# Attention probabilities of the second blocks: divided by their sum as rows ahead of the transposition, instead of scaling the finished values

## The chip, the core and the metric

The kernel runs on one core of one Trainium2 chip. The metric is device time of one execution in microseconds (us); lower is better. Engines are named as in the profile: PE (TensorE matmul), PEld (its weight loads), DVE (VectorE), ACT (ScalarE), POOL (GpSimd), SP (SyncE, which issues the weight transfers).

## What is computed

A program of two stacks on 256 tokens of width 1024, all in float32. First come two layers of a first block (stages b0 and b1). Then come two layers of a second block (stages d0 and d1), each followed by its experts (e00 to e03 and e10 to e13). The change touches only the attention of the second block, which the reference gives as

```
def attend(q, k, v, mask, sink):
    s = jnp.einsum('bqkgd,bskd->bkgqs', q, k, preferred_element_type=jnp.float32) * (HEAD_DIM ** -0.5)
    if mask is not None:
        s = jnp.where(mask, s, NEG_INF)
    if sink is not None:
        sk = jnp.broadcast_to(sink.astype(jnp.float32)[None, :, :, None, None], s.shape[:-1] + (1,))
        p = jax.nn.softmax(jnp.concatenate([s, sk], axis=-1), axis=-1)[..., :-1]
    else:
        p = jax.nn.softmax(s, axis=-1)
    return jnp.einsum('bkgqs,bskd->bqkgd', p.astype(v.dtype), v)
```

There are two branches of it: branch a (8 heads, no mask, no sink) and branch b (8 heads, a window mask and a sink). In d0 the latent tokens attend to latent and context keys (512 columns) and the context tokens to themselves (256 columns); in d1 only the latent tokens are left (512 columns).

## The kernel before, in words

**Units, pairs and steps.** A unit is one head and one block of 128 queries: its scores are a tile of 128 x 512 (or 128 x 256 for the context stream). Four units (two heads, two query blocks) make a pair, and a pair is one step. d0 has 16 steps: 0 to 3 are branch a with 512 columns, 4 to 7 branch a with 256, 8 to 11 branch b with 512, 12 to 15 branch b with 256. d1 has 8 steps, 0 to 3 of branch a and 4 to 7 of branch b, all with 512 columns. That makes 24 steps and 96 units: 64 of 512 columns and 32 of 256.

**One unit.** PE makes the scores (job `sa`/`sb`, line 995). DVE takes their maximum (L1826; in branch b a mask addition L1825 goes ahead and a minimum L1829 follows). ACT takes the exponential into the row tile `pr2` (L1436) and leaves the row's sum in one column of `sums`. PE transposes the row in pieces of 128 (job `turna`/`turnb`, L999, recorded at L679), ACT copies the transposed pieces out of the bank (L1428). When four units are there, PE makes the values (job `vala`/`valb`, L1010).

**The normalization of before.** Once per step DVE takes the reciprocals of four sums (L1836; in branch b the sink is added first, L1835) into `parts`. Behind the values PE makes four small products that spread those reciprocals over 64 partitions (L1015, with `parts` broadcast against the identity). ACT copies the values out (L1441), and DVE multiplies them with the spread reciprocals in the bank (L1841), which frees the bank.

**Order.** Every engine runs its own list of instructions in order; semaphores join them. One list of jobs, made by `dense_jobs`, is walked by PE, ACT and DVE alike, and each does its part of a job at that place. The next step's scores are issued inside this step (`ahead`), and other products are put into the step as cover (`front`) or behind its values (`back`):

```
        b, p = "ab"[step // n], step % n
        turns = [("turn" + b, 4 * p + i) for i in range(4)]
        ahead = [("s" + "ab"[(step + 1) // n], (4 * p + 4 + i) % (4 * n)) for i in range(4)] if step + 1 < 2 * n else []
        out += turns[:2] + ahead[:2] + front + turns[2:] + ahead[2:] if front else turns + ahead
        out += [("val" + b, p)] + back
```

`front` is a projection of queries (`qb`) or of a gate (16 matmul records, 512 columns wide in d0, 256 in d1). d0's steps 0 to 2 have no front. `back` is, by step:

- d0: step 0 a rotation (`swap`), 3 the norm of a query tile (`ss`), 4 to 6 a `swap` and an `ss`, 7 a `swap`, 8 to 15 one product of the branch (`bra`), at the end also a gate. d0's step 0 comes behind a `swap` and an `ss`.
- d1: steps 0 to 2 a `swap` and an `ss`, 3 `swap`, `ss`, a gate and a `swap`, 4 to 7 `bra`, a gate, `bra`. d1's step 0 too comes behind a `swap` and an `ss`.

On DVE a `swap` is three products in `turn_tile` (L1790, L1791, L1793). An `ss` is a mean (L1808), then three steps on ACT (L1275 to L1277), then two more on DVE (L1583, L1584) and a scaling (L1813); DVE stands at the wait for ACT meanwhile. A `bra` is `merge` (L1969) and then `modulate` (L1558), which multiplies rows of a streamed weight chunk with the condition row: two of 128 x 1024 per `bra` in d0, one in d1.

The weights come through a ring of six slots (L626), issued by SP as PE or DVE gives slots back.

Of the kernel before, what the change touches and what calls it, by code (L numbers as in the profile page):

```python
# [21 lines left out]
ALU = mybir.AluOpType  # L22
# [3 lines left out]
P = 128  # L26
T = 256
# [79 lines left out]
def pairs(layer):  # L107

    return [(s, p) for s in range(2 if layer == 0 else 1) for p in range(HB // 2)]
# [313 lines left out]
def two_stacks(nc, weights, held, const, par1, par2, c_rows, x_cols, positions, out, per):  # L423
    ctx = ExitStack()
    with ctx:
# [145 lines left out]
        def blocks_of(places):  # L571

            out = []
            for a in places:
                if len(a.shape) == 3:
                    out += [a[:, k:k + 2] for k in range(0, a.shape[1], 2)]
                else:
# [5 lines left out]
                 "softplus_ready", "lat_ready", "q_scaled", "k_scaled", "sb_ready", "q_ready", "k_ready", "top_ready",  # L583
                 "probs_ready", "probs_normed", "merged_ready", "conv_ready", "gate_ready", "hid_ready", "c_ready", "product_done",
                 "angle_ready", "rows_ready", "picked_ready", "egate_ready", "logits_ready", "affinities_ready",
                 "parts_ready", "values_ready", "first_gate")
        (raw_ready, next_raw, gain_ready, up_ready, matrix_ready, shift_ready, picks_ready, one_ready, angles_done, logits_copied, sq_ready, tile_squared, sum_ready, next_sum, norm_log, root_ready, h_scaled, h_ready, act_step, dve_step, log_ready, softplus_ready,
         lat_ready, q_scaled, k_scaled, sb_ready, q_ready, k_ready, top_ready, probs_ready, probs_normed,
         merged_ready, conv_ready, gate_ready, hid_ready, c_ready, product_done, angle_ready, rows_ready, picked_ready,
         egate_ready, logits_ready, affinities_ready, parts_ready, values_ready, first_gate) = [book.semaphore(n) for n in names]  # L590
        c_in, const_in, par_in, x_in, second_in, pos_in, out_done = [ctx.enter_context(nc.semaphore(n)) for n in (
            "c_in", "const_in", "par_in", "x_in", "second_in", "pos_in", "out_done")]
        front_in = [ctx.enter_context(nc.semaphore(f"front{n}_in")) for n in range(4)]
# [79 lines left out]
        def _(pe):  # L673
# [265 lines left out]
            def dense(layer):  # L939
# [7 lines left out]
                for job, i in dense_jobs(layer):  # L947
                    b = job[-1]
                    n = "ab".find(b)
                    if job == "kk":  # L950
                        from_h("kk", i, kv, 2 * i, 2 * T, (2 if layer else 1) if i == 0 else 0)
                    elif job == "vv":
                        bank = R.bank("vv", i)
                        groups = []
                        for j in range(2):
                            tok = 2 * i + j
                            rhs = [ring[:, kv % SLOTS, k * 512:(k + 1) * 512].rearrange("p (a c n) -> p a c n", a=2, c=2)[:, :, 1]
                                   for k in range(KT)]
                            groups.append((bank[:, j * 256:(j + 1) * 256].rearrange("p (a n) -> p a n", a=2),
                                           [(h[:, k, tok * P:(tok + 1) * P], rhs[k]) for k in range(KT)]))  # L960
                        product("vv", i, groups)
                        if i == (1 if layer else 0):
                            used.append(kv)
                    elif job in ("qa", "qb"):
                        c = R.chunk(job)
                        if i == 0:
                            pe.wait_ge(*R.loaded(c))
                        from_h(job, i, c, i, nt)
                        if i == 3:
                            used.append(c)  # L970
                    elif job == "ss":

                        pe.wait_ge(*R.evac(*NORMED[i]))
                        w = 2 * T if i < 2 else nt
                        product("ss", i, [(R.bank("ss", i)[:, 0:w], [(block64, sq2[:, i % 4, 0:w])])])
                    elif job == "swap":
                        pe.wait_ge(*(k_scaled if i < 2 else q_scaled).take())
                        product("swap", i, [(R.bank("swap", i)[:, 0:T], [(swap32, raw2[i][:, 0:T])])])
                    elif job == "khalf":
                        pe.wait_ge(*k_ready.take())  # L980
                        product("khalf", i, [(R.bank("khalf", i)[:, :], [(swap64, kf2[:, i])])])
                    elif job in ("gatea", "gateb"):
                        gate(b, i, nt)
                    elif job == "bra":
                        branch("a", i, nt)
                    elif job in ("sa", "sb"):
                        s, hd, qt = unit(layer, i)
                        half, kv_head = hd % 2, hd // 4
                        if i == 0 and b == "a":
                            pe.wait_ge(*R.evac("khalf", 1))  # L990
                        if s == 0 and i % 4 == 0:
                            pe.wait_ge(*q_ready.take())
                        k = (kf2 if half == kv_head else kg2)[64 * half:64 * half + 64, n, s * T:2 * T]
                        q = (qf2, qb2)[n][64 * half:64 * half + 64, hd // 2, s * T + qt * P:s * T + (qt + 1) * P]
                        product(job, i, [(R.bank(job, i)[:, 0:2 * T - s * T], [(q, k)])])
                    elif job in ("turna", "turnb"):
                        s, hd, qt = unit(layer, i)
                        pe.wait_ge(*R.evac("s" + b, i))
                        turned(job, i, [(R.bank(job, i)[:, k * P:(k + 1) * P], pr2[:, i % 4, k * P:(k + 1) * P])  # L999
                                        for k in range(4 - 2 * s)])  # L1000
                    else:
                        s, p = pairs(layer)[i]
                        kts = 4 - 2 * s
                        bank = R.bank(job, i)
                        pe.wait_ge(*R.evac("turn" + b, 4 * i + 3))
                        pe.wait_ge(*R.free(job, i))
                        for k in range(kts):
                            for j in range(2):
                                v = vt2[:, k + 2 * s, n * P + p // 2 * 64:n * P + p // 2 * 64 + 64]
                                mm(bank[64 * j:64 * j + 64, 0:T], v, pt2[:, j, k * T:(k + 1) * T], k == 0, k == kts - 1)  # L1010
                        pe.wait_ge(*parts_ready.take())
                        for qt in range(2):
                            for j in range(2):
                                u = 4 * (i % 2) + 2 * qt + j
                                mm(bank[64 * j:64 * j + 64, T + qt * P:T + qt * P + P], parts[:, u:u + 1].to_broadcast([P, 64]),  # L1015
                                   ident, True, True, R.filled(job, i) if qt and j else None)
                branch("b", 0, nt)
                for t in range(1, KT):
                    if t >= 2:
# [211 lines left out]
        def _(act):  # L1231
# [160 lines left out]
            def dense(layer):  # L1392
# [4 lines left out]
                for job, i in dense_jobs(layer):  # L1397
# [32 lines left out]
                    elif job in ("sa", "sb"):  # L1430
                        s, hd, qt = unit(layer, i)
                        w, u = 2 * T - s * T, i % 8
                        act.wait_ge(*top_ready.take())
                        if b == "b":
                            A(sinks[:, u:u + 1], q2(layer, "sink", hd), ACT.Exp, bias=topm[:, u:u + 1])
                        A(pr2[:, i % 4, 0:w], R.bank(job, i)[:, 0:w], ACT.Exp, bias=topm[:, u:u + 1],  # L1436
                          accum_out=sums[:, u:u + 1]).then_inc(*R.freed(job, i))
                    elif job in ("vala", "valb"):
                        s, p = pairs(layer)[i]
                        act.wait_ge(*R.full(job, i))  # L1440
                        A(y2[b][:, p, s * T:(s + 1) * T], R.bank(job, i)[:, 0:T], ACT.Copy).then_inc(*values_ready.inc())  # L1441
                q_scaled.skip(2)
                for t in range(2, KT):
                    gate("b", t, nt)
# [89 lines left out]
        def _(dve):  # L1534
# [3 lines left out]
            def settle(ins):  # L1538

                ins.then_inc(*dve_step.inc())  # L1540
                dve.wait_ge(*dve_step.take())
# [253 lines left out]
            def dense(layer):  # L1795
# [4 lines left out]
                for job, i in dense_jobs(layer):  # L1800
# [16 lines left out]
                    elif job in ("sa", "sb"):  # L1817
# [10 lines left out]
                            settle(ins)  # L1828
                            ins = TS(top, top, nsink[:, hd:hd + 1], None, ALU.min)  # L1829
                        ins.then_inc(*top_ready.inc())  # L1830
                    elif job in ("turna", "turnb") and i % 4 == 2:
                        us = slice(4 * (i // 4 % 2), 4 * (i // 4 % 2) + 4)
                        dve.wait_ge(*R.evac("s" + b, i + 1))
                        if b == "b":
                            settle(TT(sums[:, us], sums[:, us], sinks[:, us], ALU.add))  # L1835
                        nc.vector.reciprocal(parts[:, us], sums[:, us]).then_inc(*parts_ready.inc())  # L1836
                    elif job in ("vala", "valb"):
                        s, p = pairs(layer)[i]
                        y = y2[b][:, p, s * T:(s + 1) * T]
                        dve.wait_ge(*values_ready.take())  # L1840
                        TT(y, y, R.bank(job, i)[:, T:2 * T], ALU.mult).then_inc(*R.freed(job, i))  # L1841
                    elif job == "bra":
                        merge("a", i, nt)
                for t in range(KT):
# [343 lines left out]
```

## Time and profile before

| what | value |
|---|---|
| median of 3 runs | 2826.58 us (2823.82 to 2828.57) |
| the profiled execution, its own time | 2828.05 us |
| its span, first to last instruction | 2826.2 us |
| mean granted TensorE clock | 0.960 of full |
| d0, steps 0 to 15 | about 1022 to 1230 us of the span |
| d1, steps 0 to 7 | about 2080 to 2194 us of the span |

Times inside the trace are microseconds from the start of the span. "Busy" is time in which an engine had an instruction; PEclk is the granted clock, 1.00 for 2.4 GHz and 0.50 for 1.2 GHz. A float32 matmul shows as two records, a transposition as one.

### The profile page before, as it was taken

The page shows a single profiled execution, that of the slowest core. Times are in us where ns is not written, and L with a number is a line of the kernel's source. Part 1 is how long each engine was busy: PE and PEld are TensorE (multiplying, and loading weights), DVE is VectorE, ACT ScalarE, POOL GpSimd, SP SyncE. Part 2 cuts the span into 40 slices and gives each one's busy share as a digit, 9 for nine tenths or more (in the row PEclk, how much of TensorE's full clock was granted, in tenths as well). Part 3 has the DMA queues.
Part 4 walks back from the last instruction along what each step waited for, and adds up shares of the span by engine and source line. Part 5 has one row for each costly group of instructions (what it writes and reads, how often), then busy time and mean ns, then how long its engine had stood idle before and what let it go on. Part 6 is the DMA issues. An engine that isn't in the chain of part 4 may idle for free.

```text
span 2826.2 us, 31349 instructions
## 1 busy us (share of the span) xinstructions
PE 2522.2 (89%) x12852; PEld 1627.9 (58%) x12852; DVE 974.7 (34%) x2112; ACT 560.2 (20%) x1261; POOL 13.4 (0%) x27
## 2 busy tenths in 40 slices
PE   7899999999999999999998998888899997756665
PEld 5678888868888744544444342342477884423232
DVE  6622641641663245444643120220254433101010
ACT  2412120331211254310001111111354001100000
POOL 0000000000000000000000000000000000000000
PEclk9999999999999999999999999999999998877787
DMA  9614654623755310134426999999612649999997
GB/s 395 264 60 179 238 227 182 275 90 126 283 225 209 120 42 30 60 119 170 186 77 252 370 427 427 428 427 428 286 60 90 271 164 421 428 427 427 427 427 325
DMA packets 53431, 711.72 MB, mean 252 GB/s; under 512 B 5807, under 2 KB 7871, under 8 KB 10161
## 3 DMA queue, kind: packets, MB, share of 16 engines
q1 hardware_dynamic: 50482, 695.13, 60.0%
q0 software_dynamic: 2816, 14.66, 1.3%
q8 instruction: 102, 1.67, 0.2%
q14 instruction: 31, 0.25, 0.0%
HBM read 708.72 MB, written 1.05 MB: 251 GB/s over the span
## 4 chain that ended last, share of the span: by engine, by line
PE 69%; DMA 24%; DVE 3%; ACT 3%; issue 1%; SPq 0%; POOL 0%; DVEq 0%; ACTq 0%
PE bank L680 68%; DMA ring<-weights 22%; DMA h<-held 2%; PE bank L679 1%; DVE ring L1558 1%; DMA X<-x_cols 1%; ACT work L1428 0%; ACT work L1436 0%; ACT work L1494 0%; DVE work L1583 0%; DVE work L1584 0%; DVE small L1826 0%; ACT work L1404 0%; ACT work L1275 0%; ACT work L1276 0%
## 5 line engine op out<-in xcount | busy, mean ns | idle before, releaser
L680 PE MATMUL bank<-h,ring 128*128 128x256 f32 (+1 forms) x3744 | 996.1, 425 | 20.9 <-ACT h L1283 13.9
L680 PEld LDWEIGHTS bank<-h,ring 128*128 128x128 f32 x3744 | 711.5, 191 | 291.0 <-issue 195.6
L680 PE MATMUL bank<-ring,work 128*32 128x256 f32 (+1 forms) x4448 | 571.4, 517 | 204.7 <-DMA ring<-weights 202.0
L680 PEld LDWEIGHTS bank<-ring,work 128*32 128x32 f32 (+1 forms) x4448 | 214.9, 133 | 538.3 <-issue 311.2
L680 PE MATMUL bank<-work,ring 128*128 128x256 f32 (+2 forms) x1824 | 476.7, 418 | 2.7 <-ACT work L1356 1.3
L680 PEld LDWEIGHTS bank<-work,ring 128*128 128x128 f32 x1824 | 345.9, 190 | 116.6 <-issue 77.7
L680 PE MATMUL bank<-work 128*128 128x128 f32 (+4 forms) x1256 | 220.5, 395 | 33.1 <-ACT work L1428 10.3
L1558 DVE SCALAR_TENSOR_TENSOR ring<-ring,crow 128x1024 f32<-128x1024 f32 x192 | 229.2, 1222 | 21.8 <-DMA ring<-weights 20.9
L2006 DVE TENSOR_TENSOR work<-bank,work 128x512 f32<-128x512 f32 (+1 forms) x32 | 17.9, 558 | 612.8 <-ACT work L1484 612.8
L680 PEld LDWEIGHTS bank<-work 128*128 128x128 f32 (+3 forms) x1256 | 145.8, 183 | 97.2 <-issue 39.2
L1611 DVE SCALAR_TENSOR_TENSOR X<-bank,mod,X 128x256 f32<-128x256 f32 x152 | 68.0, 481 | 227.1 <-PE bank L680 226.2
L1494 ACT ACTIVATE work<-bank 32x512 f32<-32x512 f32 (+1 forms) x128 | 61.7, 482 | 297.2 <-PE bank L680 296.1
L1752 DVE SCALAR_TENSOR_TENSOR work<-bank,pars,work 128x254 f32<-128x254 f32 (+1 forms) x176 | 76.8, 478 | 106.8 <-ACT work L1372 105.3
L680 PE MATMUL bank<-work,cst 128*128 128x256 f32 (+5 forms) x280 | 75.7, 409 | 18.0 <-DVE work L1939 11.4
L1372 ACT ACTIVATE work<-bank,pars 128x256 f32<-128x256 f32 x88 | 44.9, 560 | 230.3 <-PE bank L680 227.9
L1484 ACT ACTIVATE work<-bank 128x512 f32<-128x512 f32 (+1 forms) x32 | 15.7, 491 | 342.6 <-PE bank L680 342.6
L1983 DVE TENSOR_SCALAR work<-bank,gains,mod 128x128 f32<-128x128 f32 x96 | 36.5, 408 | 126.0 <-PE bank L680 125.5
L1477 ACT ACTIVATE cst<-bank 128x512 f32<-128x512 f32 (+1 forms) x48 | 23.6, 491 | 276.8 <-PE bank L680 276.6
L1969 DVE SCALAR_TENSOR_TENSOR work<-cst,bank 128x512 f32<-128x512 f32 (+1 forms) x48 | 26.6, 554 | 140.8 <-PE bank L680 131.2
L679 PEld LDWEIGHTS bank<-cst,work 128*128 128x128 f32 (+1 forms) x452 | 52.1, 141 | 39.1 <-issue 32.5
L1826 DVE TENSOR_REDUCE small<-bank 128x1 f32<-128x512 f32 (+1 forms) x96 | 55.0, 598 | 46.9 <-PE bank L680 45.5
L680 PEld LDWEIGHTS bank<-work,cst 128*128 128x128 f32 (+1 forms) x280 | 48.9, 192 | 37.7 <-DVE work L1939 11.9
(198 smaller groups left out, 1345.4 us busy)
## 6 DMA issues: line engine op xcount, KB each, us to landing
ring<-weights SPq DMA_DIRECT2D x326, 2048.0 KB, 19.8
ring<-weights SPq DMA_DIRECT2D x8, 1024.0 KB, 12.6
h<-held POOLq DMA_DIRECT2D x2, 2048.0 KB, 32.0
cst<-held POOLq DMA_DIRECT2D x2, 768.0 KB, 25.6
work<-held POOLq DMA_DIRECT2D x2, 768.0 KB, 31.0
X<-x_cols SPq DMA_DIRECT2D x1, 1024.0 KB, 16.4
X<-x_cols POOLq DMA_DIRECT2D x1, 1024.0 KB, 17.8
crow<-held POOLq DMA_DIRECT2D x2, 512.0 KB, 22.8
```

Of the source, the lines that this page charges most:

```text
L679: ins = nc.tensor.matmul(o, l, r, start=start, stop=stop, is_transpose=True) if turn else \
L680: nc.tensor.matmul(o, l, r, start=start, stop=stop)
L1372: ins = A(cv[:, half * T:(half + 1) * T], up_of(p, half), ACT.Identity, scale=q1(L, "cw", 2 * 2 * FT + i), bias=q1(L, "cb", i))
L1477: A(sig2[:, t % 2, 0:nt], R.bank("gate" + b, t)[:, 0:nt], ACT.Tanh, scale=0.5).then_inc(*R.freed("gate" + b, t))
L1494: ins = A(ye[32 * e:32 * e + 32, s, wide_n * n:wide_n * n + wide_n], R.bank("ey", e)[rows_n * n + 32 * s:rows_n * n + 32 * s + 32, 0:wide_ ...
L1558: ins = STT(junk[:, :] if first else tile, tile, 1.0, row, ALU.mult, ALU.mult, accum_out=to[:, t, s:s + 1])
L1611: ins = STT(X[:, t, c], R.bank(job, t)[:, c], mod[:, tile0 + t, s:s + 1], X[:, t, c], ALU.mult, ALU.add)
L1752: ins = STT(cv[:, o + back:o + T], up_of(p, half)[:, 0:T - back], q1(L, "cw", (2 - back) * 2 * FT + half * FT + p), cv[:, o + back:o + T], ...
L1826: ins = nc.vector.tensor_reduce(top, bank[:, 0:w], AX, ALU.max, negate=True)
L1969: STT(to, sig2[:, t % 2, 0:nt], 1.0, R.bank("br" + b, t)[:, 0:nt], ALU.add, ALU.mult).then_inc(*R.freed("br" + b, t))
L1983: ins = TS(slots_of(xs[:, d], s), slots_of(R.bank(job, d)[:, 0:2 * P], s), gains[:, d, s:s + 1], mod[:, 24 + d, s:s + 1], ALU.mult, ALU.add)
L2006: TT(ae[:, e % 2, 0:wide_n], R.bank("eg", e)[:, 0:wide_n], sge[:, e % 2, 0:wide_n], ALU.mult).then_inc(*R.freed("eg", e))
```

## The change

Each unit's row of probabilities is divided by its sum where it lies in `pr2`, before PE transposes it: DVE takes the reciprocal of one column and multiplies the row with it, in place. PE's transposition waits for that (`rows_divided`) instead of the exponential. The four products that spread reciprocals, the four-column reciprocal and the multiplication of the values are gone, and ACT's copy of the values frees their bank. In the list of DVE the division stands at the place of the job `turna`/`turnb`.

```
                     elif job in ("turna", "turnb"):
                         s, hd, qt = unit(layer, i)
-                        pe.wait_ge(*R.evac("s" + b, i))
+                        pe.wait_ge(*rows_divided.take())
                         turned(job, i, [(R.bank(job, i)[:, k * P:(k + 1) * P], pr2[:, i % 4, k * P:(k + 1) * P])
                                         for k in range(4 - 2 * s)])
...
                             for j in range(2):
                                 v = vt2[:, k + 2 * s, n * P + p // 2 * 64:n * P + p // 2 * 64 + 64]
-                                mm(bank[64 * j:64 * j + 64, 0:T], v, pt2[:, j, k * T:(k + 1) * T], k == 0, k == kts - 1)
-                        pe.wait_ge(*parts_ready.take())
-                        for qt in range(2):
-                            for j in range(2):
-                                u = 4 * (i % 2) + 2 * qt + j
-                                mm(bank[64 * j:64 * j + 64, T + qt * P:T + qt * P + P], parts[:, u:u + 1].to_broadcast([P, 64]),
-                                   ident, True, True, R.filled(job, i) if qt and j else None)
+                                mm(bank[64 * j:64 * j + 64, 0:T], v, pt2[:, j, k * T:(k + 1) * T], k == 0, k == kts - 1,
+                                   R.filled(job, i) if j and k == kts - 1 else None)
...
                         act.wait_ge(*R.full(job, i))
-                        A(y2[b][:, p, s * T:(s + 1) * T], R.bank(job, i)[:, 0:T], ACT.Copy).then_inc(*values_ready.inc())
+                        A(y2[b][:, p, s * T:(s + 1) * T], R.bank(job, i)[:, 0:T], ACT.Copy).then_inc(*R.freed(job, i))
...
-                    elif job in ("turna", "turnb") and i % 4 == 2:
-                        us = slice(4 * (i // 4 % 2), 4 * (i // 4 % 2) + 4)
-                        dve.wait_ge(*R.evac("s" + b, i + 1))
+                    elif job in ("turna", "turnb"):
+                        s, hd, qt = unit(layer, i)
+                        u, row = i % 8, pr2[:, i % 4, 0:2 * T - s * T]
+                        dve.wait_ge(*R.evac("s" + b, i))
                         if b == "b":
-                            settle(TT(sums[:, us], sums[:, us], sinks[:, us], ALU.add))
-                        nc.vector.reciprocal(parts[:, us], sums[:, us]).then_inc(*parts_ready.inc())
-                    elif job in ("vala", "valb"):
-                        s, p = pairs(layer)[i]
-                        y = y2[b][:, p, s * T:(s + 1) * T]
-                        dve.wait_ge(*values_ready.take())
-                        TT(y, y, R.bank(job, i)[:, T:2 * T], ALU.mult).then_inc(*R.freed(job, i))
+                            settle(TT(sums[:, u:u + 1], sums[:, u:u + 1], sinks[:, u:u + 1], ALU.add))
+                        settle(nc.vector.reciprocal(parts[:, u:u + 1], sums[:, u:u + 1]))
+                        TS(row, row, parts[:, u:u + 1], None, ALU.mult).then_inc(*rows_divided.inc())
                     elif job == "bra":
                         merge("a", i, nt)
```

The semaphores `parts_ready` and `values_ready` go, `rows_divided` comes.

## Rows read from the trace of the kernel before

**Rows 1.** The page: busy time by engine, and the chain that ended last.

```profile
PE 2522.2 (89%) x12852; PEld 1627.9 (58%) x12852; DVE 974.7 (34%) x2112; ACT 560.2 (20%) x1261; POOL 13.4 (0%) x27
...
PE 69%; DMA 24%; DVE 3%; ACT 3%; issue 1%; SPq 0%; POOL 0%; DVEq 0%; ACTq 0%
```

**Rows 2.** Busy by stretch: length, PE, PEld, DVE, ACT, POOL, PEclk, DMA share, GB/s.

```profile
1106.00:1236.00 130.00, 127.59 (x529) 63.86 (x530) 55.12 (x140) 45.91 (x142) 0.00 (x0) 1.00 0.10 35
1236.00:1520.00 284.00, 284.00 (x663) 125.78 (x662) 137.33 (x239) 16.40 (x26) 0.00 (x0) 1.00 0.42 169
```

**Rows 3.** Groups by line and form: shapes, count, busy us, mean ns, idle before.

```profile
L680 PE MATMUL bank<-cst,small 128*64 128x128 f32 x192 | 14.8, 275 | 0.0
...
L1808 DVE TENSOR_SCALAR work<-bank 128x512 f32<-128x512 f32 x8 | 5.5, 692 | 6.5 <-PE bank L680 6.4
...
L1718 DVE TENSOR_SCALAR work<-work,small 128x256 f32<-128x256 f32 x8 | 2.8, 353 | 0.3
...
L1717 DVE RECIPROCAL small<-small 128x1 f32<-128x1 f32 x16 | 2.5, 154 | 0.5 <-ACT work L1349 0.5
...
L1854 DVE TENSOR_SCALAR work<-work,pars 128x512 f32<-128x512 f32 x4 | 1.9, 486 | 0.1
```

**Rows 4.** Timeline of d0, step 8 to 9: start, length, engine, line.

```profile
1125.80 1.04 PE L679 MATMUL bank<-cst,work 128*128 128x128 f32 x8
1126.01 0.69 DVE L1969 SCALAR_TENSOR_TENSOR work<-cst,bank 128x512 f32<-128x512 f32 x1 [1.77 <-PE bank L680]
...
1128.90 0.30 DVE L1825 TENSOR_TENSOR bank<-bank,cst 128x128 f32<-128x128 f32 x1
```

**Rows 5.** Timeline of d0, step 4 to 5.

```profile
1068.98 0.42 DVE L1790 TENSOR_TENSOR cst<-bank,cst 128x256 f32<-128x256 f32 x1
...
1069.50 0.60 PE L679 MATMUL bank<-cst,work 128*128 128x128 f32 x4
...
1075.24 0.76 DVE L1826 TENSOR_REDUCE small<-bank 128x1 f32<-128x256 f32 x2
```

**Rows 6.** Timeline of d0, steps 0 to 3.

```profile
1022.41 1.91 PE L679 MATMUL bank<-cst,work 128*128 128x128 f32 x16
...
1026.92 0.75 DVE L1813 SCALAR_TENSOR_TENSOR work<-work,pars 128x512 f32<-128x512 f32 x1
...
1033.26 2.45 DVE L1826 TENSOR_REDUCE small<-bank 128x1 f32<-128x512 f32 x4
...
1042.41 1.09 PE L679 MATMUL bank<-cst,work 128*128 128x128 f32 x8
```

**Rows 7.** Timeline of d1: ahead of steps 0, 1 and 5.

```profile
2080.74 1.04 PE L679 MATMUL bank<-cst,work 128*128 128x128 f32 x8
...
2083.81 0.48 DVE L1813 SCALAR_TENSOR_TENSOR work<-work,pars 128x256 f32<-128x256 f32 x1
...
2091.64 1.04 PE L679 MATMUL bank<-cst,work 128*128 128x128 f32 x8
...
2095.58 0.48 DVE L1813 SCALAR_TENSOR_TENSOR work<-work,pars 128x256 f32<-128x256 f32 x1
...
2151.02 1.04 PE L679 MATMUL bank<-cst,work 128*128 128x128 f32 x8
...
2151.56 1.22 DVE L1558 SCALAR_TENSOR_TENSOR ring<-ring,crow 128x1024 f32<-128x1024 f32 x1
```

**Rows 8.** Timeline of PE behind three idle stretches (in brackets).

```profile
2024.92 11.60 PE L680 MATMUL bank<-h,ring 128*128 128x512 f32 x22 [5.18 <-ACT h L1283]
...
2080.21 0.70 PE L680 MATMUL bank<-work,cst 128*128 128x256 f32 x2 [2.03 <-ACT work L1404]
...
2124.10 3.46 PE L680 MATMUL bank<-work 128*64 128x256 f32 x16 [1.80 <-ACT work L1428]
```

**Rows 9.** Busy and granted clock behind two of these stretches, columns as in rows 2.

```profile
2024.92:2028.42 3.50, 3.50 (x4) 1.48 (x5) 3.50 (x10) 3.50 (x10) 0.00 (x0) 0.50 0.29 122
2080.21:2083.21 3.00, 3.00 (x16) 1.95 (x17) 0.74 (x2) 1.67 (x5) 0.00 (x0) 1.00 0.41 87
```

More of the change, by code:

```diff
@@ L585, in two_stacks @@
                  "angle_ready", "rows_ready", "picked_ready", "egate_ready", "logits_ready", "affinities_ready",
-                 "parts_ready", "values_ready", "first_gate")
+                 "rows_divided", "first_gate")
         (raw_ready, next_raw, gain_ready, up_ready, matrix_ready, shift_ready, picks_ready, one_ready, angles_done, logits_copied, sq_ready, tile_squared, sum_ready, next_sum, norm_log, root_ready, h_scaled, h_ready, act_step, dve_step, log_ready, softplus_ready,
@@ L589, in two_stacks @@
          merged_ready, conv_ready, gate_ready, hid_ready, c_ready, product_done, angle_ready, rows_ready, picked_ready,
-         egate_ready, logits_ready, affinities_ready, parts_ready, values_ready, first_gate) = [book.semaphore(n) for n in names]
+         egate_ready, logits_ready, affinities_ready, rows_divided, first_gate) = [book.semaphore(n) for n in names]
         c_in, const_in, par_in, x_in, second_in, pos_in, out_done = [ctx.enter_context(nc.semaphore(n)) for n in (
```

## The prediction, made before the result was known

> **What bounds the kernel now.** I read the page first: PE is busy 89% of the span, and 69% of the chain that ended last is PE, 24% waits for streamed weights [rows 1]. The windows then tell which of the two holds where the change lies. Over d0's branch b PE is busy 127.59 of 130.00 us while the DMA engines are used a tenth, and behind the attention it is busy all of 284.00 us at a DMA share of 0.42 [rows 2]. So the attention is bound by PE's list, no transfer waits behind it, and later stages have no slack in which a delay would vanish: what the steps lose or gain goes to the end. DVE is busy 34% [rows 1]; its load is no bound. What counts is the place of its work: the timelines show what DVE is still doing when PE starts the next step's transpositions.
>
> **What goes away.** The spreading products: 192 records, 14.8 us of PE [rows 3], 0.62 us a step, back to back with other work, so nearly all of it is path. DVE's multiplication of values and the four-column reciprocals are not on the path: nobody waits for them but the bank.
>
> **What comes.** Per unit a reciprocal of one column, 154 ns, and the product of a row with a column. The product has rows of its own kind: 353 ns for 256 columns and 486 for 512, in place of one tile in the other [rows 3]. The upper bound is a 512-wide one that reads a bank, 692 ns [rows 3]; I take 486, whose operands lie as here, and keep 0.2 us a division for the range. With some 0.05 us for the wait between the two, a division D is 0.69 us for 512 columns and 0.55 for 256; branch b adds the sink first, one column more, some 0.19: 0.88 and 0.74. A second division follows about one D later. All 96 come to some 64 us of DVE, which would fit. But PE's transposition now waits for DVE, and DVE gets to a division only behind everything that the list puts ahead of it: the `back` jobs of the step before. Those run on DVE while PE, until now, transposes, scores and starts the cover. The cover (`front`) stands behind the first two transpositions on PE, so it hides nothing any more; the other two divisions run under it and cost nothing.
>
> **Step by step.** In each place: when is DVE free, plus two divisions, plus the last transposition (0.5 us for 512 columns, 0.27 for 256), against the end of the pair of transpositions now.
>
> Behind `bra` in d0 (ahead of steps 9 to 15): the transpositions start at 1125.80, the merge at 1126.01, and DVE is through merge and both modulations at 1128.90 [rows 4], 3.1 us later. With 512 columns 3.1 + 2 x 0.88 + 0.5 - 1.0 is 4.3 us late, three times; with 256 columns 3.1 + 2 x 0.74 + 0.27 - 0.55 is 4.3, four times. Together 30.
>
> Behind `swap` and `ss` in d0 (ahead of steps 5 to 7): transpositions at 1069.50, DVE begins the rotation at 1068.98 and is held by the norm, ACT's part of it included, until 1075.24 [rows 5]. 5.74 + 2 x 0.55 + 0.27 - 0.55 is 6.5 us, three times; ahead of step 4 there is no rotation and I take 6.0. Together 25.5.
>
> Behind a lone `swap` (ahead of step 8, and of d1's step 4): three products of 0.42 [rows 5] and two divisions: 0.15 + 1.3 + 1.76 + 0.5 - 1.0, 2.7 each, 5.4.
>
> d0's steps 0 to 3: transpositions start at 1022.41, while DVE ends the norm at 1027.67 [rows 6]. Four divisions, paced at 0.6 us since the next begins as one drains, let the last transposition end at 1030.7 instead of 1024.3. From there on each step is scores, four maxima in 2.45 us [rows 6], four divisions: estimated from these rows, step 1 ends its transpositions at 1039.3 (the rotation is ahead of it on DVE), step 2 at 1045.5, and the second of step 3 at 1050.4, where it is 1043.5 now [rows 6]. Pairs without cover thus keep their pace of some 6 us with DVE as the pacer, and 7.0 us is lost once. The spreading products of steps 0 to 2 are within this sum.
>
> d1: ahead of step 0 DVE ends the norm at 2084.29 where transpositions start at 2080.74: 3.55 + 1.38 + 0.5 - 1.04 is 4.4. Ahead of steps 1 to 3 it ends at 2096.06 against 2091.64: 4.42 + 1.38 + 0.5 - 1.04 is 5.2, three times. Ahead of steps 5 to 7 the one modulation starts at 2151.56 and gives way 1.2 us later, 1.7 us behind the transpositions at 2151.02: 1.7 + 1.76 + 0.5 - 1.04 is 2.9, three times [rows 7]. Together 28.7.
>
> Losses: 30 + 25.5 + 5.4 + 7 + 28.7 = 96.6. Against them the spreading products of 21 steps, 12.6 us. Waits of PE for ACT ahead of the values get shorter, because the maxima run earlier against the cover: the one of 1.80 us in d1 goes, with the slow stretch behind it (3.46 us for 16 records, a stretch at half level) [rows 8], and I allow 2.5 us for smaller ones; 6 in all. Net +78 us if PE keeps its full clock.
>
> **The clock.** It will not. Behind an idle stretch of 5.18 us PE ran at 1.2 GHz (granted 0.50) for the next 3.5 us; behind 2.03 us it stayed at 2.4 GHz, behind 1.80 us it fell [rows 8, 9]. The new stalls leave PE idle some 6 us five times and 4 us seven times in d0, 4 to 5 us four times in d1: 16 that resemble the first row. Six more, of 2 to 3 us, resemble the others; I let two or three of them fall. A fall costs half of 3.5 us, 1.75, less what the transpositions that are paced by divisions hide: 1.6. 18.5 x 1.6 is 30 us. The Trainium skill (TensorE: Matmul & The Clock Gate, The HAM clock gate) says that the half rate is the default state and that activity releases it; by that all six short ones could fall too, and the sum would be 5 us more; the trace agrees for the long row and is divided for the short ones.
>
> **Sum.** 78 + 30 = +108 us. Against the profiled execution's own 2828.05 us that is 2936; its time is 1.5 us above the median of the runs, so 2935 against 2826.58.
>
> **Rivals.** (1) Faster: the divisions are hidden. The rows to be divided are exponentiated a step earlier, and DVE idles 1.77 us just before the merge [rows 4]. If DVE got to the first two divisions there, ahead of the `back` jobs, PE would lose the spreading products and wait for nothing: -14.8 and about 2 of shorter waits, 2810 us. It is decided by which comes first on DVE's queue, the division of units 0 and 1 or the merge and norm of the step before; the list puts the division second. 4 in 100. (2) The clock holds at 2.4 GHz because each step's cover is long and dense: 2826.6 + 78 = 2905. For it speaks the row with 2.03 us, against it the one with 5.18. 12 in 100. (3) All 22 stretches fall, each with 2.2 us lost because the half level outlasts the stall's end, and the wide products take 692 ns (0.2 x 2 at some 15 places, 6 us): 78 + 48 + 6, 2959 us. 16 in 100. (4) The experts, bound by the stream (the 24% of rows 1), take up d0's delay, since slots fill while PE stalls: only d1's 31 us stay, with falls some 37, 2864. Against it: six slots are little, and the attention's own window shows the DMA engines idle nine tenths, with full slots [rows 2]. 6 in 100. That nothing measurable happens (losses and gains level out) gets 2 in 100.
>
> **Numbers.** The forecast as summed keeps 60 in 100, between 2918 and 2950. The range reaches from below rival 2 to beyond rival 3, 2893 to 2968, and leaves out rivals 1 and 4 and tails. About 0.2%, 6 us, is what a measurement of this kernel can tell from no change: faster 0.04, same 0.02, slower 0.94.
>
> **What would show it.** Right: ahead of the transpositions (L679) PE's idle is released by DVE, and it sums to 80 us and more; d0's attention takes some 75 us longer, d1's some 30; behind `bra` in d0 the transpositions start some 4 us after the last `bra` product; divisions of 512 columns are near 486 ns; granted clock dips to 0.5 recur in both attention stages, where it was 1.00. The divisions under the cover have nobody waiting for them. Wrong: first transpositions that start right behind the `back` products, DVE doing divisions in front of the merge, the clock at 1.00 throughout, or expert stages that get shorter by what the attention lost.

## The result, and the profile after

The kernel after takes 2952.17 us (median, 2950.63 to 2955.35) where the one before took 2827.57 beside it: a ratio of 1.044, 95% interval 1.0421 to 1.046. That is 125 us lost; 108 were forecast. The profiled execution's own time is 2951.61 us, its span 2949.8, its mean granted clock 0.941 (0.960 before).

The page of after, busy time, chain, and the group of the transpositions (line L679 as before):

```profile
PE 2557.2 (87%) x12660; PEld 1632.7 (55%) x12660; DVE 1019.9 (35%) x2292; ACT 564.5 (19%) x1261; POOL 13.5 (0%) x27
...
PE 69%; DMA 23%; DVE 5%; ACT 2%; issue 1%; another core or an unknown queue 0%; SPq 0%; POOL 0%; DVEq 0%; ACTq 0%
...
L679 PE MATMUL bank<-cst,work 128*128 128x128 f32 (+1 forms) x452 | 85.4, 326 | 94.9 <-DVE work L1833 90.8
```

Against [rows 1], PE has 192 instructions fewer and yet 35 us more of busy time: 14.8 us of work went [rows 3], so some 50 us came: work at a lower clock, and transpositions that stand between two divisions and count as busy. DVE has 45 us more to do, 35% of the span. The new thing stands at the end of the last line: 90.8 us in which PE stood still ahead of a transposition, released by the row product on DVE (L1833).

DVE's groups of after (by line and form) and PE's waits in the two attention stretches, 1018 to 1320 and 2150 to 2340 us (total, times, longest):

```profile
L1833 DVE TENSOR_SCALAR work<-work,small 128x512 f32<-128x512 f32 x64 | 31.1, 486 | 2.3
L1832 DVE RECIPROCAL small<-small 128x1 f32<-128x1 f32 x96 | 15.4, 161 | 2.0
L1833 DVE TENSOR_SCALAR work<-work,small 128x256 f32<-128x256 f32 x32 | 11.3, 353 | 1.1
L1831 DVE TENSOR_TENSOR small<-small 128x1 f32<-128x1 f32 x48 | 7.3, 153 | 0.1
```

```profile
PE bank L679 <- DVE work L1833: 62.3, 17, 6.1
...
PE bank L679 <- DVE work L1833: 28.5, 8, 4.9
```

The four groups sum to 65 us, and the row products take the very 486 and 353 ns that [rows 3] gave. Busy time by stretch (length, PE, PEld, DVE, ACT, POOL, granted clock, DMA share, GB/s) for d0's attention, d1's, and the first 284 us of the experts:

```profile
1018.00:1320.00 302.00, 234.77 (x806) 111.29 (x805) 122.10 (x344) 99.63 (x274) 0.00 (x0) 0.86 0.08 28
2150.00:2340.00 190.00, 157.31 (x745) 112.60 (x744) 95.47 (x244) 68.39 (x173) 0.00 (x0) 0.91 0.21 80
...
1320.00:1604.00 284.00, 284.00 (x663) 125.67 (x663) 139.71 (x242) 16.41 (x26) 0.00 (x0) 1.00 0.43 170
```

The granted clock in d0's attention, 1.00 before [rows 2], is 0.86; in d1's it is 0.91, where it was 0.99 before (2075 to 2200 us). From the last product ahead of the first transposition to the last pair of transpositions, d0's attention takes 86.7 us longer than before and d1's 36.2; 75 and 30 were forecast. The experts behind d0 look as they did in [rows 2]: 284.00 of 284.00 us busy with 663 records. They take up nothing of the delay: the lag behind the kernel before is 86.8 us at d0's last transpositions (1313.45 against 1226.67) and 89.1 us ahead of d1's first (2169.32 against 2080.21).

One place says how it comes about: d0, ahead of step 9, DVE and PE together (start, length; in brackets the idle time before and what ended it). It answers to [rows 4].

```profile
1166.09 3.70 PE L680 MATMUL bank<-work,ring 128*128 128x512 f32 x8
...
1169.83 0.69 DVE L1961 SCALAR_TENSOR_TENSOR work<-cst,bank 128x512 f32<-128x512 f32 x1 [3.06 <-PE bank L680]
1170.44 1.22 DVE L1553 SCALAR_TENSOR_TENSOR crow<-ring,crow 128x1024 f32<-128x1024 f32 x1
...
1171.58 1.22 DVE L1553 SCALAR_TENSOR_TENSOR ring<-ring,crow 128x1024 f32<-128x1024 f32 x1
...
1172.73 0.15 DVE L1831 TENSOR_TENSOR small<-small 128x1 f32<-128x1 f32 x1
...
1173.66 1.97 PE L679 MATMUL bank<-cst,work 128*128 128x128 f32 x8 [3.86 <-DVE work L1833]
...
1175.56 2.08 PE L680 MATMUL bank<-work 64*128 64x512 f32 x4
```

DVE idles 3.06 us, waiting for PE's `bra` product; its own list forbids it to divide the rows meanwhile, although their exponentials are long there. When the product is done, DVE merges and modulates (L1961, L1553), and now PE idles 3.86 us. The scores behind the stall take 2.08 us where four at full clock take 1.13.

### The profile page after: what moved, and what is told of

Same layout as the page of the kernel before. It is cut to its first block, busy times and chain, and to the rows that moved or that the text cites. A ratio compares the mean times of both kernels' runs of the same rounds, so it can differ in the third digit from the quotient of the medians.

```text
span 2949.8 us, 31145 instructions
## 1 busy us (share of the span) xinstructions
PE 2557.2 (87%) x12660; PEld 1632.7 (55%) x12660; DVE 1019.9 (35%) x2292; ACT 564.5 (19%) x1261; POOL 13.5 (0%) x27
## 4 chain that ended last, share of the span: by engine, by line
PE 69%; DMA 23%; DVE 5%; ACT 2%; issue 1%; another core or an unknown queue 0%; SPq 0%; POOL 0%; DVEq 0%; ACTq 0%
PE bank L680 67%; DMA ring<-weights 21%; PE bank L679 2%; DMA work<-held 1%; DVE ring L1553 1%; DMA X<-x_cols 1%; DVE work L1833 0%; DVE crow L1553 0%; DVE work L1578 0%; DVE work L1579 0%; DVE work L1808 0%; DVE small L1821 0%; ACT work L1423 0%; ACT work L1270 0%; ACT work L1272 0%
## 5 line engine op out<-in xcount | busy, mean ns | idle before, releaser
L680 PE MATMUL bank<-h,ring 128*128 128x256 f32 (+1 forms) x3744 | 1008.6, 429 | 20.6 <-ACT h L1278 13.9
L680 PE MATMUL bank<-work 128*128 128x128 f32 (+4 forms) x1256 | 233.5, 417 | 30.8 <-DMA work<-held 10.2
L1553 DVE SCALAR_TENSOR_TENSOR ring<-ring,crow 128x1024 f32<-128x1024 f32 x192 | 229.3, 1221 | 21.7 <-DMA ring<-weights 20.8
L679 PE MATMUL bank<-cst,work 128*128 128x128 f32 (+1 forms) x452 | 85.4, 326 | 94.9 <-DVE work L1833 90.8
L679 PEld LDWEIGHTS bank<-cst,work 128*128 128x128 f32 (+1 forms) x452 | 60.0, 163 | 142.5 <-DVE work L1833 110.5
L1961 DVE SCALAR_TENSOR_TENSOR work<-cst,bank 128x512 f32<-128x512 f32 (+1 forms) x48 | 26.6, 555 | 171.6 <-PE bank L680 162.2
## 6 DMA issues: line engine op xcount, KB each, us to landing
ring<-weights SPq DMA_DIRECT2D x8, 1024.0 KB, 12.6
```

The lines of the kernel that those rows point to most:

```text
L679: ins = nc.tensor.matmul(o, l, r, start=start, stop=stop, is_transpose=True) if turn else \
L680: nc.tensor.matmul(o, l, r, start=start, stop=stop)
L1553: ins = STT(junk[:, :] if first else tile, tile, 1.0, row, ALU.mult, ALU.mult, accum_out=to[:, t, s:s + 1])
L1961: STT(to, sig2[:, t % 2, 0:nt], 1.0, R.bank("br" + b, t)[:, 0:nt], ALU.add, ALU.mult).then_inc(*R.freed("br" + b, t))
```

## The experiments

**What the removal alone is worth.** Division and its wait are taken out; nothing normalizes the probabilities of the second blocks in this kernel.

```diff
-                        pe.wait_ge(*rows_divided.take())
+                        pe.wait_ge(*R.evac("s" + b, i))
...
-                    elif job in ("turna", "turnb"):
...
-                        settle(nc.vector.reciprocal(parts[:, u:u + 1], sums[:, u:u + 1]))
-                        TS(row, row, parts[:, u:u + 1], None, ALU.mult).then_inc(*rows_divided.inc())
```

> The kernel after without the division and its wait: the transposition waits for the exponential as before. Left out is the normalization of the second blocks' probabilities altogether, so this is what the removal alone is worth. Theory (the spreading products lie on PE's path, back to back with other work): 2827.6 - 14.8 - 2, some 2811 us (2807 to 2816), clock as before. Rival (they lie in waits that are there anyway): within 4 us of 2827.6.

Measured: 2815.62 us against 2827.33, ratio 0.9961 (0.9948 to 0.9974), clock 0.962: at the upper edge of the theory's range. So the spreading products lie on the path, worth 11.7 us for all 24 steps (7.4 to 14.7 by the interval), where they are busy 14.8. The price of the division is then 2952.2 - 2815.6, some 137 us.

**The wait without the product.** Only the reciprocal is left, at the same place.

```diff
...
-                        settle(nc.vector.reciprocal(parts[:, u:u + 1], sums[:, u:u + 1]))
-                        TS(row, row, parts[:, u:u + 1], None, ALU.mult).then_inc(*rows_divided.inc())
+                        nc.vector.reciprocal(parts[:, u:u + 1], sums[:, u:u + 1]).then_inc(*rows_divided.inc())
```

> The kernel after without the product of a row with its column: the vector engine still takes the reciprocal at the same place, and the transposition waits for that. Left out is the division of the rows itself. Theory (place, not work): each stall is shorter by two products at most (about 1 us of 4 to 6 us), nearly all stay: 22 x 0.9 and 3 for the steps without cover, some 2929 us (2920 to 2940). Rival (the 44 us of products on the vector engine are what costs): most of the loss goes, under 2870.

Measured: 2932.35 us, ratio 1.0378 (1.0358 to 1.0397), where the theory had 2929 (2920 to 2940). PE's waits of this kernel (total, times, longest):

```profile
PE bank L679 <- DVE small L1832: 79.4, 22, 5.8
```

The 42 us of row products are worth some 20 us of the loss (2952.2 - 2932.4); reciprocals of one column stand at the end of the same 22 stalls. What costs most is when DVE comes to the division.

**The work without the wait.** The kernel before, with as many instructions on a scratch tile at the division's place, and nobody waiting.

```diff
...
+                        row, one = spent2[:, 0:2 * T - s * T], ones[:, 0:1]
+                        dve.wait_ge(*R.evac("s" + b, i))
+                        if b == "b":
+                            settle(TT(small[:, 44:45], one, one, ALU.add))
+                        settle(nc.vector.reciprocal(small[:, 44:45], one))
+                        settle(TS(row, row, one, None, ALU.mult))
...
```

> The kernel before with the divisions' work added at the place where the kernel after has it (a reciprocal and a product of 512 or 256 columns per unit, in branch b a sum too, all on a scratch tile), with nobody waiting for it; nothing is left out. Theory (the vector engine has room, only the wait costs): 2827, at most 12 more where the maxima of steps without cover come later (2824 to 2840). Rival (load of the vector engine): 2870 or more.

Measured: 2846.19 us against 2825.00, ratio 1.007 (1.0053 to 1.0087). A miss for both: 21 us, more than the 12 allowed, far from the 45 of the rival. Of them d0's attention has 8, five in its steps 0 to 2 without cover, and d1's 10. The timeline of this kernel in d1, ahead of the values of step 3, shows one way that it takes:

```profile
2132.80 0.48 DVE L1838 TENSOR_SCALAR crow<-crow,cst 128x512 f32<-128x512 f32 x1
...
2133.52 0.49 DVE L1838 TENSOR_SCALAR crow<-crow,cst 128x512 f32<-128x512 f32 x1
...
2134.38 0.69 DVE L1826 TENSOR_REDUCE small<-bank 128x1 f32<-128x512 f32 x1
...
2135.36 0.29 ACT L1435 ACTIVATE small<-pars,small 128x1 f32<-128x1 f32 x1 [3.32 <-DVE small L1829]
...
2137.93 1.09 ACT L1428 ACTIVATE work<-bank 128x512 f32<-128x512 f32 x2
...
2139.07 3.25 PE L680 MATMUL bank<-work 128*64 128x256 f32 x14 [3.24 <-ACT work L1428]
```

The dummy divisions push back the maximum of the next step; ACT, which takes its exponentials before it copies the transposed rows, stands 3.32 us at that maximum, and PE 3.24 us at the copy. So divisions at this place have a second, smaller price by way of ACT (PE's waits for these copies sum to 18.4 us in this kernel, 10.3 before). In the kernel after it is covered: PE's waits for these copies sum to 4.8 us there (L1423, 4.1 in d0 and 0.7 in d1).

**The place on DVE's list.** The first divisions of a step (two, or four without cover) are put right behind the last score maximum, ahead of the step before's rotation, norm, merge and modulation: at all places, only past merges, or only past rotations and norms.

```diff
-                for job, i in dense_jobs(layer):
+                for job, i in early_jobs(layer, ("norm", "merge")):
...
+    for first in [n for n, x in enumerate(jobs) if x[0] in ("turna", "turnb") and x[1] % 4 == 0]:
+        at = first
+        while jobs[at - 1][0] not in ("sa", "sb"):
+            at -= 1
+        kind = "merge" if "bra" in [x[0] for x in jobs[at:first]] else "norm"
+        if kind in past:
...
+            where = out.index(jobs[at - 1]) + 1
+            out[where:where] = run
```

> The kernel after, with one thing moved: on the vector engine's list the next step's first divisions (two, or four where a step has no cover) stand directly behind the last score maximum, ahead of the rotation, norm, merge and modulation of the step before. All the divisions are still made. Theory (the loss is the place of the division on the vector engine's queue, plus the clock falls that the stalls bring): the stalls ahead of the first transpositions go, and with them the falls; the spreading products stay away. Of the 125 us, some 5 may stay in steps 0 to 2 of d0, which have no cover, so 2952 - 125 - 13 + 5, some 2819 us (2808 to 2830), and idle of PE ahead of the transpositions under 15 us. Rival (the vector engine has too much to do, or the extra step exponential-division-transposition is itself too long): 2935 us or more, stalls as they were or moved behind the products of the step.

> The same move, but only at places where merge and modulation stand ahead of the division (ahead of steps 9 to 15 of d0 and 5 to 7 of d1). All the divisions are still made. Theory (place): each of the seven places in d0 gives back 6.3 us and the spreading product's 0.6 with it, each of the three in d1 some 4: 2952 - 48 - 12, some 2892 us (2882 to 2904). Rival (load of the vector engine): within 10 us of 2952.

> The same move, but only at places where a rotation or a norm stands ahead of the division (steps 0 to 8 of d0, steps 0 to 4 of d1). All the divisions are still made. Theory (place): of the 44 us that d0 has lost by step 8 all but some 5 comes back, of the 26 or so of d1 all: 2952 - 39 - 26 - 7, some 2880 us (2868 to 2895), and the gains of this kernel and of the one with the merge places sum to the gain of the kernel with both, within 6 us. Rival (load of the vector engine): within 10 us of 2952.

Measured: all places 2824.17 us, ratio 0.9988 (0.9978 to 0.9998); merges alone 2889.57, 1.0218 (1.0202 to 1.0234); rotations and norms alone 2880.98, 1.0187 (1.0171 to 1.0203). All three lie in the theory's ranges. The gains, 62.6 and 71.2, sum to 133.8, against 128.0 for both at once: each place pays for itself. The timeline of the kernel with all places moved, ahead of step 9, stands beside the fence of after:

```profile
1126.01 3.70 PE L701 MATMUL bank<-work,ring 128*128 128x512 f32 x8
...
1126.99 0.49 DVE L1854 TENSOR_SCALAR work<-work,small 128x512 f32<-128x512 f32 x1
...
1127.78 0.49 DVE L1854 TENSOR_SCALAR work<-work,small 128x512 f32<-128x512 f32 x1
1129.55 1.04 PE L700 MATMUL bank<-cst,work 128*128 128x128 f32 x8
1129.75 0.69 DVE L1982 SCALAR_TENSOR_TENSOR work<-cst,bank 128x512 f32<-128x512 f32 x1 [1.49 <-PE bank L701]
```

Both divisions lie under the `bra` product, in DVE's former idle time; PE goes on without a gap, in 1.04 us. Its busy time in the two attention stretches, and its waits for the division there (d0, then d1):

```profile
1018.00:1320.00 302.00, 292.45 (x1013) 137.97 (x1012) 165.42 (x417) 102.49 (x282) 0.00 (x0) 1.00 0.19 74
2080.00:2200.00 120.00, 112.19 (x605) 81.00 (x604) 75.05 (x203) 59.62 (x154) 0.00 (x0) 1.00 0.19 71
```

```profile
PE bank L700 <- DVE work L1854: 2.4, 4, 0.9
...
PE bank L700 <- DVE work L1854: 2.7, 3, 1.7
```

5.1 us of waits are left of 90.8, and the clock is whole. The same work on the same engine, elsewhere in its list, costs 128 us less; the load of DVE is refuted as the cause. Of the kernels here that normalize it is the shortest, but with 0.9978 to 0.9998 it counts as the same as the kernel before. Against leaving the normalization out it lacks 8.5 us.

**All four divisions early.** To get at those, the third and fourth division of each step were moved too.

```diff
-            run = [jobs[first]]
-            while jobs[first + len(run)][0] == jobs[first][0]:
-                run.append(jobs[first + len(run)])
+            run = [(jobs[first][0], jobs[first][1] + n) for n in range(4)]
```

> The kernel with the divisions moved ahead, and in it the divisions of a step's third and fourth unit moved too: all four stand directly behind the last score maximum of the step before. All the divisions are still made. Theory (what that kernel still loses against leaving the normalization out altogether, some 8 us, is divisions that come late behind rotations and norms, in d1 above all): 2824 - 4, some 2820 us (2814 to 2824). Rival (rotations, norms and merges, and with them later maxima, now come later, and TensorE waits for those): 2826 or more.

Measured: 2825.09 us, ratio 0.9994 (0.9986 to 1.0003): between the theory's range and the rival's, no gain over the two moved first, and nothing that can be told from the kernel before. Waits for the division fall to 1.8 us in the whole span, but those for ACT's copies rise to 11.5 (7.0 with two moved): what one list gains, the other loses, probably by the way that the dummy divisions showed; no run tests that here.

**The clock.** Products that nobody uses keep PE busy in its stalls; the waits stay.

```diff
...
+FILL = ([13, 5, 0, 0, 14, 14, 14, 14, 6] + 7 * [8], [10, 11, 11, 11, 5, 5, 5, 5])
...
+                        if i % 4 == 0:
+                            pe.wait_ge(*R.free(job, i))
+                            for _ in range(FILL[layer][i // 4 + (len(pairs(layer)) if b == "b" else 0)]):
+                                mm(R.bank(job, i)[:, :], ident, h[:, 0, 0:2 * T], True, True)
                         pe.wait_ge(*rows_divided.take())
```

> The kernel after with matrix products added that nobody uses (5 to 14 of 512 columns, into the bank that the transposition then overwrites), placed where TensorE stands still ahead of the first transposition, so that it is busy there; nothing is left out, and no wait is taken away. Theory (the falls of the clock cost some 46 us, more than the 30 of the sum): the stalls' own length stays, the half level goes, 2952 - 46, some 2906 us (2900 to 2914). The sum as predicted (falls worth 30 us): some 2922 (2916 to 2928). Rival (the clock costs nothing, the stalls are just longer than thought): within 6 us of 2952 or above it.

Measured: 2982.12 us, ratio 1.0552 (1.0527 to 1.0578), far above the first two ranges. By its number it lies in the rival's ("or above it"), but it does not speak for the rival: a product shows as two records of 0.44 us, so the filling was twice as long as the stalls (eight products, 7.03 us together, in a stall of 3.86) and itself held up the transpositions. It tells one thing: the granted clock was 1.00 in both stretches. The next run has half as many.

> The kernel after with unused matrix products in TensorE's stalls once more, now so many that they end just before the divisions do: in the run before, each counted for two records of 0.44 us, and a stall of 3.9 us got 7.0 us of them. Nothing is left out, no wait is taken away. Theory (the falls of the clock cost more than the sum had): TensorE's busy time grew by 35 us where 15 us of work were taken away, so 50 us of it is the half level: 2952 - 50 and some 4 for products that end late, some 2906 us (2898 to 2914), granted clock again near 0.96. The sum as predicted (falls worth 30 us): 2922 (2916 to 2930). Rival (the clock costs nothing, or the products only take the stalls' place): 2945 or more.

Measured: 2915.18 us against 2826.05, ratio 1.0309 (1.0292 to 1.0326). That lies in none of the three ranges: just above the theory's (to 2914) and just below the one by the sum as predicted (from 2916). Its timeline ahead of step 9, its stretches, and its waits for the division:

```profile
1158.90 3.60 PE L683 MATMUL bank<-h,cst 128*128 128x512 f32 x8
1162.92 1.45 PE L682 MATMUL bank<-cst,work 128*128 128x128 f32 x8 [0.43 <-DVE work L1840]
1164.30 1.13 PE L683 MATMUL bank<-work 64*128 64x512 f32 x4
```

```profile
1018.00:1320.00 302.00, 287.64 (x990) 132.57 (x989) 138.00 (x370) 100.46 (x275) 0.00 (x0) 1.00 0.13 49
2140.00:2330.00 190.00, 181.26 (x854) 128.71 (x853) 98.68 (x246) 64.05 (x162) 0.00 (x0) 0.99 0.27 101
```

```profile
PE bank L682 <- DVE work L1840: 12.6, 25, 0.9
```

The filling ends just before the division does (0.43 us), so the stall is as long as ever, and the scores behind it are back at 1.13 us. 2952.2 - 2915.2 = 37 us of the loss is the half level; 2915.2 - 2826.0 = 89 us is standing still, less what was saved. Each taken against the kernel before beside it, the half level is 124.6 - 89.1 = 35.5. (One fall is left in it, ahead of d1's step 0: ten filling records take 6.15 us there, 4.45 elsewhere.) The 50 us of the expectation were too many, since busy time also holds transpositions that stand between two divisions: they are busy 73.6 us here (L682), at full clock, and 66.5 us in the kernel without divisions.

## Why the prediction came out as it did

The mechanism, its places and the sign were right: the division waits on DVE's list behind the step before's work, and PE behind the division. The sum was 17 us short, inside the range: some 10 of them in the stalls, 7 in the clock. Since the filled kernel parts standing still from the clock, both terms can be judged. A step's lengthening is the distance between the starts of two steps' first transpositions, less that distance before; for instance from step 9 to 10: 1196.86 - 1173.66 = 23.20 in after, 1183.80 - 1162.92 = 20.88 filled, and 1142.68 - 1125.80 = 16.88 before.

| step | predicted at full clock (loss - 0.6) | filled | after | so a fall costs |
|---|---|---|---|---|
| d0, behind `bra` (9 to 10) | 3.7 | 4.0 | 6.3 | 2.3 |
| d0, behind `swap`, `ss` (5 to 6) | 5.9 | 6.1 | 7.6 | 1.5 |
| d1, behind `swap`, `ss` (1 to 2) | 4.6 | 4.3 | 6.1 | 1.8 |
| d1, behind `bra` (5 to 6) | 2.3 | 2.8 | 4.2 | 1.4 |

**The stalls** were right to within half a microsecond a step in these four places. D from [rows 3] and the ends of DVE's work from [rows 4 to 7] hold. d0's start came out at 8.3 in the filled kernel up to step 3, 7.0 foretold, since each of the steps 0 to 2 grew by 0.5 to 1.1 us instead of keeping its pace; ahead of step 8 it was 1.4, 2.1 foretold. The +78 came out as 89, or some 87 without the fall left in it, in the main from small things: 0.3 to 0.5 on each of the ten `bra` places (3.6 together), 1.3 at d0's start, and some 3 that gather between the two attention stages. The removal of the spreading products (12.6 in the sum for 21 steps, 11.7 measured for all 24) is right within its interval. The 6 us of shorter waits came as foretold: the slow stretch of [rows 8] is gone (there the shift of after against before drops from 114.2 to 110.3 us, 0.6 of it a spreading product), and PE's waits for ACT's copies fell from 6.7 to 4.1 us in d0.

**The clock is the term that was mis-sized most for its size**: "18.5 x 1.6 is 30 us", measured 37. Both factors were low. The count: followed through the granted clock of after, 21 of the 22 stalls were followed by a fall, and so were five of the six short ones. The price: 37 / 21 is 1.8 each, not 1.6. The 3.5 us behind it is the length of the stretch that [rows 9] shows, not of the half level, which goes on there: from 2028.42 to 2028.80 the clock of before is still 0.50, so that row gives 3.9 us. And one price does not fit all stalls. The subtraction of the table, done for the seven places behind `bra` in d0, gives 2.3, 2.7, 1.2, 2.5, 2.3, 2.1 and 1.7 us (the last from the first to the second pair of step 15); summed over all places it gives 36. The stretches of after in and behind its stalls (columns as above, the granted clock behind POOL's) answer to [rows 9]:

```profile
1028.53:1034.30 5.77, 5.77 (x26) 4.20 (x28) 2.43 (x8) 2.48 (x5) 0.00 (x0) 0.65 0.76 258
1038.85:1042.40 3.55, 3.55 (x18) 3.05 (x20) 1.61 (x6) 1.89 (x4) 0.00 (x0) 0.57 0.00 0
1067.60:1070.00 2.40, 0.00 (x0) 0.00 (x0) 0.66 (x1) 1.64 (x3) 0.00 (x0) 1.00 0.00 0
1070.10:1073.19 3.09, 0.00 (x0) 0.00 (x0) 2.70 (x6) 0.14 (x1) 0.00 (x0) 0.50 0.00 0
1073.19:1079.00 5.81, 5.81 (x15) 2.85 (x16) 1.98 (x8) 1.78 (x6) 0.00 (x0) 0.68 0.00 0
...
1172.50:1173.66 1.16, 0.00 (x1) 0.00 (x1) 1.09 (x6) 0.00 (x0) 0.00 (x0) 0.50 0.00 0
1173.66:1179.20 5.54, 5.54 (x14) 2.84 (x15) 2.09 (x8) 1.42 (x4) 0.00 (x0) 0.50 0.00 0
1179.30:1185.30 6.00, 6.00 (x15) 2.61 (x14) 2.22 (x8) 1.59 (x5) 0.00 (x0) 1.00 0.01 3
...
1220.40:1226.00 5.60, 5.60 (x18) 3.35 (x19) 2.90 (x13) 2.58 (x8) 0.00 (x0) 0.71 0.00 0
...
2267.76:2271.70 3.94, 3.91 (x13) 1.73 (x13) 0.67 (x3) 1.19 (x2) 0.00 (x0) 0.57 0.00 0
2309.82:2313.40 3.58, 3.45 (x19) 2.95 (x20) 2.10 (x9) 1.20 (x2) 0.00 (x0) 1.00 0.00 0
```

The last of them begins behind a stall as long as those of the two steps before, and there the clock held:

```profile
2309.82 1.45 PE L679 MATMUL bank<-cst,work 128*128 128x128 f32 x8 [2.45 <-DVE work L1833]
```

Behind the stall of 3.86 us ahead of step 9 PE worked a whole 5.5 us at 1.2 GHz and was at 2.4 GHz only from 1179.30 on. A mean of 0.68 over 5.81 us means 2 x (1 - 0.68) x 5.81 = 3.7 us at the lower level, behind a stall of 5.66; likewise 4.0 behind 5.87 and 3.4 behind 2.45, and only 3.2 behind another stall of 3.86, the one that ends at 1220.40. Over all 21 falls it is 3.1 to 4.3 us of work behind fifteen stalls and 5.2 to 6.4 behind six: five of the seven behind `bra` in d0 and the one ahead of d1's step 0 (4.16 us). The rows inside the stalls show a part of the reason. In the stall of 5.66 us the clock was still 1.00 up to 1070.00 and 0.50 from 1070.10 on, so 3.1 us of the half level ran off while PE stood still; in the stall of 3.86 us that ends at 1173.66 it was 1.2 us. Why the clock falls at one point of a stall and not another stays open here.

**The rivals.** (1) Hidden divisions were decided by the order on DVE's list, as stated: with that order turned round the 125 us are gone. At 2824 it is not 2810: against the kernel without normalization, d0 loses 2.9 us up to step 3, where transpositions without cover keep the divisions' pace, and d1's attention 3.6. (2) A full clock: refuted by 0.86 and 0.91; its 2905 is 10 us under the filled kernel. (3) Its count of 22 falls was right but for one, its 2.2 each (1.8 measured) and its 692 ns (486) too high; the result lies between the forecast and it. (4) The experts absorb nothing: 284.00 us busy of 284.00, the same 663 records, and a lag that does not shrink.

## What to carry to other kernels

Work that moves between engines is to be costed by where it lands on the new engine's list, not by its length: 65 us of divisions cost 137 us in one place and some 9 in another, on an engine that is busy a third of the time. Look for the idle gap of that engine just ahead of the work it would be queued behind, and issue the new work there. Where a repeated stall of a few microseconds arises on TensorE, count a fall of the clock for nearly each (21 of 22 here) and give its price a range (1.1 to 2.7 us here): the length of the stall alone does not fix it, as three stalls of 3.86 us cost 2.3, 2.7 and 1.2 us in clock.

## What was not expected of the hardware

The longer stall was not the dearer one: 3.7 to 4.0 us of work at the lower level behind stalls of 5.7 to 6.1 us, but 5.2 to 6.4 behind five of the seven of 3.7 to 3.9. And a short stall can go either way: behind 2.03 us in after the clock was lower, behind 2.16 us in the kernel with the divisions moved it stayed at 1.00 for the next 3.4 us, as behind the 2.03 of [rows 8, 9]. Of after's three stalls of 2.45 us two were followed by a fall and one was not. The Trainium skill (TensorE: Matmul & The Clock Gate, The HAM clock gate) names the half rate as the default state that activity releases; the half level behind 21 of the 22 new stalls agrees, and those that held at 2.03, 2.16 and 2.45 us show that not every pause brings it.
